# Second mixing layer by token tile: the second tile's mixing placed between the first tile's picks

**Trace summary.** The page is one execution under the profiler, slowest core; times in us unless marked ns, Lnnn a source line. Parts: engine busy times, 40 slices in busy tenths (PEclk is TensorE's granted clock), DMA queues, the critical chain, the costliest instruction groups (busy, mean ns, idle before and its releaser), DMA issues.

```text
span 1437.5 us, 19206 instructions
## 1 busy us (share of the span) xinstructions
PE 1289.3 (90%) x7268; PEld 833.1 (58%) x7268; DVE 848.4 (59%) x2097; ACT 422.1 (29%) x974; POOL 292.7 (20%) x269
## 2 busy tenths in 40 slices
PE   7999998999999999999999989999877777777776
PEld 4446788986579878887888544444333332333322
DVE  7527866546563247232115867777777777777654
ACT  1215223121351136453003243333322322223212
POOL 0000000000000100000003344456543444444420
PEclk9999999999999999999999999999999999999999
DMA  9444100343324344432457999999999999999994
GB/s 308 158 151 133 33 3 3 118 146 117 118 89 151 110 136 148 127 106 88 146 209 297 421 421 403 421 421 421 421 421 421 421 421 420 422 421 420 422 422 202
DMA packets 68972, 367.98 MB, mean 256 GB/s; under 512 B 9295, under 2 KB 12751, under 8 KB 35793
## 3 DMA queue, kind: packets, MB, share of 16 engines
q0 software_dynamic: 37152, 269.50, 45.3%
q1 hardware_dynamic: 31586, 96.99, 20.4%
q10 hardware_dynamic: 144, 0.26, 0.0%
HBM read 365.67 MB, written 1.06 MB: 255 GB/s over the span
## 4 chain that ended last, share of the span: by engine, by line
PE 55%; DMA 24%; DVE 7%; ACT 2%; issue 1%; DVEq 0%; ACTq 0%
PE bank L1845 16%; PE bank L2491 11%; DMA arena<-peer_in,arena 7%; DMA row<-peer_in,arena 7%; DMA cst<-peer_in,arena 7%; PE bank L2437 3%; PE bank L1383 3%; DMA res<-peer_in,arena 2%; PE bank L1463 2%; PE bank L1440 2%; PE bank L805 2%; PE bank L614 1%; PE bank L604 1%; PE bank L1515 1%; PE bank L2425 1%
## 5 line engine op out<-in xcount | busy, mean ns | idle before, releaser
L2491 PE MATMUL bank<-arena 128*128 128x512 f32 x584 | 276.7, 614 | 65.1 <-ACT arena L2595 65.1
L2491 PEld LDWEIGHTS bank<-arena 128*128 128x128 f32 x584 | 109.1, 194 | 218.2 <-issue 217.9
L1845 PE MATMUL bank<-arena,ring 128*128 128x256 f32 (+2 forms) x1104 | 232.3, 371 | 2.2 <-DVE arena L2266 1.4
L1845 PEld LDWEIGHTS bank<-arena,ring 128*128 128x128 f32 x1104 | 198.8, 190 | 32.0 <-DVE arena L2266 1.8
L2732 DVE CUSTOM_DVE_ANT_0 arena<-arena 128x1024 f32<-128x1024 f32 x146 | 176.8, 1222 | 54.6 <-DMA arena<-peer_in,arena 54.4
L2777 POOL DMA_INDIRECT arena<-peer_in,arena x146 | 167.3, 1146 | 183.5 <-PE bank L2491 162.0
L2595 ACT ACTIVATE arena<-cst,arena 128x128 f32<-128x128 f32 x256 | 88.9, 394 | 133.8 <-DVE arena L2681 132.5
L2587 ACT ACTIVATE arena<-arena 128x2 f32<-128x2 f32 x129 | 38.0, 295 | 261.6 <-DVE arena L2732 261.5
L2491 PE MATMUL bank<-ring,arena 128*128 128x512 f32 x160 | 76.7, 623 | 21.7 <-ACT arena L2595 21.6
L2777 POOL DMA_INDIRECT row<-peer_in,arena x18 | 19.3, 1072 | 312.5 <-DVE arena L2669 276.3
L2491 PE MATMUL bank<-cst,arena 128*128 128x512 f32 x140 | 68.7, 624 | 13.6 <-ACT arena L2595 13.5
(11 more groups left out here) (400 smaller groups left out, 1982.1 us busy)
## 6 DMA issues: line engine op xcount, KB each, us to landing
ring<-stream_in SPq DMA_DIRECT2D x155, 512.0 KB, 3.6
ring<-stream_in SPq DMA_DIRECT2D x8, 384.0 KB, 6.5
arena<-stream_in SPq DMA_DIRECT2D x6, 512.0 KB, 7.2
arena<-peer_in,arena POOLq DMA_INDIRECT x146, 33.4
row<-rows_in SPq DMA_DIRECT2D x4, 512.0 KB, 18.7
cst<-cst_in SPq DMA_DIRECT2D x1, 1868.0 KB, 18.5
row<-rows_in POOLq DMA_DIRECT2D x2, 512.0 KB, 6.3
cst<-rg_w_in SPq DMA_DIRECT2D x1, 1024.0 KB, 7.9
```

The costliest lines, as they stand in the source:

```text
L1845: mm = nc.tensor.matmul(bank[:, first:first + width], slot[:, at + k * cols:at + (k + 1) * cols], src[:, k, :], start=k == 0, stop=k == kt ...
L2491: mm = nc.tensor.matmul(core.banks[2 * t + b][:, :], diag[i % ND], value_half(i, b), start=False, stop=last)
```

**Starting point.**

| what | us |
| --- | --- |
| median of the timed executions | 1432.72 |
| the profiled execution, its span | 1437.5 |
| `mix` of the first tile ends on TensorE | 752.0 |
| the first pick is issued | 767.42 |
| TensorE busy in the span | 1289.3 |
| VectorE busy | 848.4 |
| ScalarE busy | 422.1 |
| DMA: bytes in the span | 367.98 MB |

**Task.**

```python
# first block: rwkv7 time mixing, then block attention with shared keys
x = x + rwkv7_time_mix(rms_norm(x, norm_a), ...)
x = x + moba_attention(rms_norm(x, norm_b), ...)
...
# _peer: the experts, one chunk of 128 tokens at a time
q = (xt @ w_q).reshape(BLOCK, PEER_HEADS, PEER_QDIM)
s1 = jnp.einsum('chd,nd->chn', q[..., :half], keys1).astype(jnp.float32)
s2 = jnp.einsum('chd,nd->chn', q[..., half:], keys2).astype(jnp.float32)
t1, i1 = lax.top_k(s1, PEER_TOPK)
t2, i2 = lax.top_k(s2, PEER_TOPK)
...
ts, sel = lax.top_k(cand, PEER_TOPK)
idx = jnp.take_along_axis(cidx, sel, axis=-1)
g = jax.nn.softmax(ts, axis=-1)
act = jax.nn.gelu(jnp.einsum('chkd,cd->chk', u[idx], xt))
coef = (g * act.astype(jnp.float32)).astype(xt.dtype)
return jnp.einsum('chk,chkd->cd', coef, v[idx])
```

**Modification.**

`second_mix` is written once for each token tile. The first pass does tile 0 (144 columns with the learned tokens), the second tile 1 (128 columns), carrying the last convolution inputs and the last recurrent state over. The second pass is not run in `second_mix`: it is kept as one generator for each engine, and `experts` takes steps from them between the picks of tile 0, at most 1.3 panels for each pick on TensorE. The weights of the second pass and of the queries of tile 1 are loaded again under keys marked "again". From the first picks on the ring has four slots, and eight buffers of 2048 columns hold picks until pick 40, then nine, and more from pick 112. The sigmoids of the layer and the experts' gelu are computed with Tanh. Queries are computed for each tile separately. The lines that carry this:

```diff
+LATE_RING = 4
+WIDE = (NM + P, P)
+KEYS = (NM + P, S)
...
+def again(t, key):
+
+    return ("again", key) if t else key
...
+        if key not in self.slot_no:
+            place = self.next_place
+            self.next_place = (place + 1) % self.ring_places
+            self.place_count[place] += 1
+            self.came_before[key], self.in_place[place] = self.in_place[place], key
+            self.slot_no[key], self.slot_at[key] = len(self.slots), (place, self.place_count[place])
+            self.slots.append(key)
+        place, count = self.slot_at[key]
+        pe.wait_ge(self.slot_loaded[place], 16 * count)
+        return self.ring[place]
...
+        def single(name, m, t, src, kt, bank, at, width, key, last):
+
+            mm = panel(name, m, t, src, kt, bank, at, width)
+            if last:
+                mm.then_inc(*full(key))
+                core.used_by(again(t, (name, m)), key)
+                g.at[key] = g.now
+            else:
+                mm.then_inc(*core.used_now(again(t, (name, m))))
...
+        def quad(name, t, n, src, b=None, bank_key=None):
+
+            key = (name, n, t)
+            bank = claim(pe, key, b)
+            for i in range(4):
+                single(name, 4 * n + i, t, src, KT, bank, i * P, P, key, i == 3)
+                yield 1.0
...
+        def mix(m, t):
+            key = ("mix", m, t)
+            bank = claim(pe, key)
+            slot = core.weights(pe, again(t, ("mix", m)))
+            y = tiles(SHARE[t], P)
+            for k in range(KT):
+                if m == 0 and k % 2 == 0:
+                    pe.wait_ge(mixed_ready[t].handle, mixed_ready[t].at(k // 2 + 1))
+                mm = nc.tensor.matmul(bank[:, 0:P], slot[:, k * P:(k + 1) * P], y[:, k, :], start=k == 0, stop=k == KT - 1)
+            mm.then_inc(*full(key))
+            core.used_by(again(t, ("mix", m)), key)
+            g.at[key] = g.now
...
+        def first_pass():
+            yield from queries_low(0)
+            yield from wide_panels("ckv", 0, CT)
+            yield from wide_panels("kr", 0, 2)
+            for n in range(len(groups(0))):
+                yield from recurrent_in(0, n)
+                if n == 0:
+                    squares_low(0)
+            pe.wait_ge(kv_normed[0].handle, kv_normed[0].at(1))
+            for n in range(len(groups(0))):
+                keys_up(0, n)
+            for half in range(2):
+                values_up(0, half)
+            pe.wait_ge(rgw_loaded.handle, 16)
+            for n in range(len(groups(0))):
+                pe.wait_ge(convolved[0].handle, convolved[0].at(min(groups(0)[n][-1] // 4, 1) + 1))
+                gates_in(0, n)
+            pe.wait_ge(q_normed[0].handle, q_normed[0].at(1))
+            for n in range(4):
+                queries_up(0, n)
+            for n in range(2):
+                yield from quad("gr", 0, n, tokens[0])
+            attention_ready(0)
+            fills = [f for n in range(2) for f in [quad("gx", 0, n, tokens[0], 2)]] + \
+                    [f for n in range(2) for f in [quad("rnn", 0, n, tiles(GR[0], P), 2)]]
+            fill = (c for f in fills for c in f)
+            done = 0
...
+        def second_pass():
+
+
+            yield from queries_low(1)
+            yield from wide_panels("ckv", 1, CT)
+            yield from wide_panels("kr", 1, 2)
+            yield from recurrent_in(1, 0)
+            yield ("ckv", 1), 3
+            squares_low(1)
+            yield 0.6
+            yield from recurrent_in(1, 1)
+            for n in range(2):
+                yield from quad("gr", 1, n, tokens[1])
+                if n == 0:
+                    yield ("xr", 0, 1), 5
+                else:
+                    yield ("xr", 1, 1), 6
+                pe.wait_ge(convolved[1].handle, convolved[1].at(n + 1))
+                gates_in(1, n)
+                yield 1.0
+            for n in range(2):
+                yield from quad("gx", 1, n, tokens[1])
+            yield ("rg", 1, 1, 1), 9
+            pe.wait_ge(rnn_ready[1].handle, rnn_ready[1].at(1))
+            for n in range(2):
+                yield from quad("rnn", 1, n, tiles(GR[1], P))
+            pe.wait_ge(kv_normed[1].handle, kv_normed[1].at(1))
+            for n in range(2):
+                keys_up(1, n)
+                yield 1.0
+            for half in range(2):
+                values_up(1, half)
+                yield 0.9
+            pe.wait_ge(q_normed[1].handle, q_normed[1].at(1))
+            for n in range(4):
+                queries_up(1, n)
+                yield 1.4
+            yield ("q2", 3, 1), 3
+            attention_ready(1)
+            for i in range(H + 9):
+                if i < H:
+                    if i % 4 == 0:
+                        pe.wait_ge(q_ready[1].handle, q_ready[1].at(2 * (i // 4) + 2))
+                        pe.wait_ge(q_turned[1].handle, q_turned[1].at(i // 4 + 1))
+                    scores(i, 1, 4 + i % 2)
+                if 5 <= i < H + 5:
+                    turn(i - 5, 1, 6 + (i - 5) % 2)
+                if 6 <= i < H + 6 and (i - 6) % 4 == 3:
+                    turn_meta((i - 6) // 4, 1, 4)
+                if i >= 9 and i % 2:
+                    j = (i - 9) // 2
+                    weigh(j, 1, 2)
+                g.at["step", i] = g.now
+                yield ("step", i), 1
+            for n in range(2):
+                yield from quad("ga", 1, n, tokens[1])
+            for n in range(4):
+                copied(pe, ("o_c", n, 1))
+            for n in range(4):
+                yield from attended(1, n)
+            yield ("att", 3, 1), 3
+            for m in range(KT):
+                mix(m, 1)
+                yield 1.0
+
+        for _ in first_pass():
+            pass
+        g.later["pe"] = second_pass()
...
+        def second_pass():
+            yield ("cq", 1), 2
+            squares_low(1, "cq")
+            yield ("ckv", 1), 2
+            squares_low(1, "ckv")
+            yield ("kr", 1), 2
+            yield ("xr", 0, 1), 2
+            keep_in(1, 0)
+            yield ("ss_kv", 1), 2
+            roots_low(1)
+            yield ("xr", 1, 1), 2
+            keep_in(1, 1)
...
+    START, RATE = -12, 1.3
+    SKEW = {"pe": 3, "act": 2, "dve": 0}
+    SECOND = HP * TOPK
+    GATED, LATER = 40, 112
...
+    free_now = [core.arena[:, seats_at + n * ROW:seats_at + (n + 1) * ROW] for n in range(5)] + [g.row_pair]
+    free_now += [core.ring_flat[:, LATE_RING * SLOT + n * ROW:LATE_RING * SLOT + (n + 1) * ROW] for n in range(2)]
+    free_gated = [g.cst[:, SPENT_EARLY:SPENT_EARLY + ROW]]
+    late_at, late_n = PLAN["k2"][0], (PLAN["seats"][0] - PLAN["k2"][0]) // ROW
+    free_later = [core.arena[:, late_at + n * ROW:late_at + (n + 1) * ROW] for n in range(late_n)]
...
+    def paced(steps, behind):
+
+
+        state = {"due": (None, 0), "over": False}
+
+        def step(i):
+            i += behind
+            while not state["over"]:
+                name, lag = state["due"]
+                if name is not None and (name not in g.at or g.at[name] + lag > i):
+                    return
+                state["due"] = next(steps, None)
+                if state["due"] is None:
+                    state["over"] = True
+        return step
...
+        steps = front()
+        pace = {"credit": 0.0, "due": None, "over": False}
+
+        def advance(i):
+
+            g.now = i
+            pace["credit"] = min(pace["credit"] + RATE, RATE)
+            while pace["credit"] > 0 and not pace["over"]:
+                if pace["due"] is not None:
+                    name, lag = pace["due"]
+                    if g.at[name] + lag > i:
+                        return
+                    pace["due"] = None
+                item = next(steps, None)
+                if item is None:
+                    pace["over"] = True
+                    g.front_over = i
+                elif isinstance(item, tuple):
+                    pace["due"] = item
+                else:
+                    pace["credit"] -= item
...
+            for q in range(TOPK // 2):
                 for k in (2 * q, 2 * q + 1):
                     i = n * TOPK + k
-                    arrived(pe, i)
-                    pe.wait_ge(diag_ready.handle, i + 1)
-                    last = h == HP - 1 and k == TOPK - 1
+                    advance(i + SKEW["pe"])
                     for b in range(2):
-                        mm = nc.tensor.matmul(core.banks[2 * t + b][:, :], diag[i % ND], value_half(i, b),
+                        if b == 0:
+                            pe.wait_ge(landed[seat[i]].handle, 16 * (turn_no[i] + 1))
+                            pe.wait_ge(diag_ready.handle, i + 1)
+                        last = h == HP - 1 and k == TOPK - 1
+                        mm = nc.tensor.matmul(core.banks[2 * t + b][:, :], diag[i % ND], places[seat[i]][:, D + b * 512:D + (b + 1) * 512],
                                               start=False, stop=last)
```

(202 more changed lines are left out.)

1245 lines of the change are left out of this document (692 added, 553 removed).

**Forecast.** The prediction took TensorE to bound the mixing and the DMA engines the picks, both full in the first 96 picks. It summed -114 us, plus 112 to 147, plus 10 to 20 for poor overlap, to 1458 us, range 1418 to 1498.

**After the run.** New time over old: 1.0105, so slower.

The change takes 1451.03 us against 1432.72 us (medians of two executions each). The ratio on record is 1.0105 (95% interval 1.0073 to 1.0137), about 15 us slower; the quotient of the two medians alone is 1.0128, inside that interval.

What follows compares the result with a forecast made beforehand.

Steps and rivals of the forecast that it cites:

- Picks begin 114 us earlier: Before the first pick: the first tile's mixing alone was to take 174 us against 288, so picks begin about 114 us earlier.
- the estimated 174: First tile's mixing: 174 us forecast against 288, since per-head VectorE and ScalarE chains have less to hide behind.
- Splitting costs TensorE almost nothing: Mixing matmuls on TensorE: 128 columns cost 114 ns against 221 ns for 256, so two passes add almost nothing.
- A second reading of 47 MB on a full resource: Among the picks: 38.3 MB mixing and about 9 MB query weights reread on full DMA engines, 112 to 147 us.
- The sum, -114 plus 112 to 147, and 10 to 20 for poor overlap: Whole kernel: 114 us gained by earlier picks, 112 to 147 lost to rereading weights, 10 to 20 added for poor overlap.
- TensorE is idle for 22% beside the picks: From the first pick at 767 us: DMA engines full at 421 GB/s, TensorE idle for 22%.
- Both full for the first 96 picks: First 96 picks: TensorE has about 340 us of work, DMA 340 to 370, with only eight buffers for picks.
- The other side, 1405 to 1410 us: Strongest opposing case: first tile's mixing ends at 145 us, second read runs at 421 GB/s without stalls, giving 1405 to 1410 us.

**Why the prediction was right, and which step of it was not.**

The main cause of the loss: the picks of the first tile were no place with room. From the first pick to the end the DMA engines were busy for 98% of the time in the kernel before and for 96% in the change, and TensorE had already been busy for 213 of the first 233 us of picks. The change starts the picks 134 us earlier and puts some 160 us of TensorE work (162 us busy when it is done alone) and a second reading of the weights (46.7 MB, 118 us of all 16 DMA engines) among them, and these use up the head start and 15 us more. The second reading decides the sign: with it left out the kernel is 2.1% faster than before (ratio 0.9789), with it 1.05% slower (1.0105). The change also computes sigmoids and gelu with Tanh and the queries by tile; no run tells what these are worth (VectorE's busy time rose from 848 to 905 us, ScalarE's fell from 422 to 410).

- **Where it landed.** 1458 us were predicted, within 1418 to 1498, and 1451 measured (1448 by the ratio). The largest chances were on within 2% and on slower by more, 0.45 each; 1.05% slower is within the first.
- **Picks begin 114 us earlier.** Right in kind, too small, and the term of the sum that was mis-sized: the first pick is issued at 633.5 us against 767.4, 134 us earlier. The first tile's mixing took 157.5 us against the estimated 174: TensorE stayed busy for 153.4 us of it, so the chains of VectorE and ScalarE had enough to hide behind.
- **Splitting costs TensorE almost nothing.** Right: 16.8 us more busy time in all. A matmul record of a mixing panel takes 123 ns at 128 columns (216.5 us over 1760) where the kernel before had 221 ns at 256.
- **A second reading of 47 MB on a full resource.** The bytes are right (46.67 MB) and so is their engine time, 118 us within the 112 to 147.
- **The sum, -114 plus 112 to 147, and 10 to 20 for poor overlap.** As an account of the DMA engines' time from the first pick on it holds. Measured, the start is 134 us earlier; the weights' queue takes 133 us there instead of 10 and the picks' queue 655 instead of 647, 130 us more; and the engines are idle for 29 us instead of 11, 18 us more. That leaves some 15 us, the measured loss. With the right head start the same terms would have given 1421 to 1466 us, so that 1458 came within 7 us of the median is in part luck.
- **What the sum cannot give is the worth of one part alone, and here reading it so would fail.** It treats the DMA engines as the one full resource. Without the second reading they were no longer full (busy for 80% from the first pick to 1000 us) and TensorE was, for 354 of 369 us. So leaving the reading out gave back 45 us and not its 118, and the early start was then worth 30 us and not its 134: a pick with a panel beside it comes every 3.5 us and not every 2.5 us. The statement that TensorE is idle for 22% beside the picks was read from 1000 to 1300 us, behind the stretch into which the work went.
- **Both full for the first 96 picks.** Right, and shown both ways: a cut of 48 us in TensorE's work brought 8 us with the loads in place and 35 us without them, each to about 6 us. The poor overlap has a place: eight picks are issued, then none for 50.6 us, as fifteen steps of mixing (up to 1.3 panels each) stand ahead of the first sum. With three steps instead the kernel took 1439.2 us (ratio 1.0009), 14 us less than the change, and no longer differed from the kernel before. A part of those 50.6 us belongs to the second reading: with it left out they were 32.6 us.
- **The other side, 1405 to 1410 us: mixing of the first tile in half its old time, and the second read at 421 GB/s without stalls.** Its own terms add up to 1402 us (1433 - 143 + 112). Its conditions held in part: the mixing took 157.5 us and not 145, the second read 118 us and not 112, and there were stalls. What the interleaving does hide was measured by taking it away: with the second tile's mixing done whole before the first sum, 1504.2 us, so it hides 52 us of the 189 that this mixing takes alone.

The Trainium skill (DMA: Bandwidth & Descriptors, "Issuing engines are not separate DMA queues") has transfers from all issuing engines run on the same 16 DMA engines and interleave. The trace agrees: from 800 to 1000 us the picks' queue takes 74.2% of the 16 engines and the weights' queue 25.0%, together 99%, at 399 GB/s.

**What to carry to other kernels.**

Before work is moved beside a stage that is bound by another resource, read the idle time of the moved work's own engine in the very slices it will land in, not the mean over the stage: here it was 20 us of 233, 8% and not 22%. If the move fills a second resource as well, an added load no longer has its full price nor a removed one its full worth; take the larger of the two sums for each stretch, and test by cutting one load with and without the other. And when a stage with few buffers is started early, let its first consumer run early too: eight transfers in flight behind fifteen steps of other work were 50 us without a new one, and three steps in place of fifteen took 14 us off the kernel.

**What the runs showed of the hardware.**

TensorE's clock took back part of a cut in its own work. With half of the contraction left out of 54 of the second tile's panels and the loads kept, TensorE stood waiting for a third of the stretch from 630 to 693 us (busy 41.6 of 63), and the granted clock was 0.78 there and 0.87 in the next, where the change had 0.94 both from its first pick to 693.9 us and from there to 800 us, busy for 78% and 91%, and the kernel without the second reading 1.00 and 0.97, busy for 99% and 97%. The busy time fell by 33 us for 48 us of work at full clock. The mean clock over the whole span fell from 0.977 to 0.965, and an estimate from these two figures, the time lost to the lower clock in either span, gives 17 us more of it, about what is missing. The same matmuls kept TensorE busy for 1306.1 us in the change, at 0.977, and for 1285.5 us without the second reading, at 0.991. The two levels are 1.2 and 2.4 GHz by the Trainium skill (TensorE: Matmul & The Clock Gate, "What's actually happening"); the mean of 0.78 is a mixture of them.

Weights loaded beside picks cost less engine time for each byte than alone, and the picks beside them more. While the kernel before does its mixing, with no pick in flight, the weights' queue moves 38.52 MB at 40.2% of 289 us, 332 GB/s. In the change, from the first pick to 1000 us, it moves 45.09 MB at 32.1% of 366.5 us, 383 GB/s. The picks' queue moves 416 GB/s by its engine time in the kernel before (125.71 MB, 1050 to 1350 us) and 393 GB/s beside the weights (89.86 MB at 62.4% of 366.5 us).
